# Second block: convolution in even and odd times on TensorE, and two heads on split rows

## The edit

The program keeps a second copy of the convolution's input, in which one half of the partitions holds the even times of 64 channels and the other half the odd times. A product over 128 rows with a 128x128 matrix of taps then does two taps for 64 channels and both parities of 128 outputs. All 31 taps of block 2 become 16 shifts x 2 halves of channels, 32 products of 128 columns. Of blocks 0 and 1, taps 0 to 23 stay on VectorE and taps 24 to 30 become 4 shifts x 2 halves each, 16 products of 128 columns. ScalarE makes the paired copy (4 instructions), copies the shared sums back into order (4), and writes block 2 in 4 instructions where it was 1; VectorE adds the shared sums in 1. One more load of 1 MB per layer brings the taps of blocks 0 and 1. The scores of a pair are now two products over 64 rows each, one on rows 0 to 63 and one on rows 64 to 127, into two banks, and the keys are kept once, without zeros; GpSimd no longer clears the two key buffers.

```diff
         def window_scores(i):
+            if i < 3:
+                for side in range(2):
+                    for t in range(NT):
+                        pe.matmul(W.scores(b, i, t)[:, side, :], b.ident_b[:, :], b.neg_b[:, 1, S * t:S * t + P * W.tiles(i, t)],
+                                  start=(t == 0), stop=False)
             for t in range(NT):
                 out, n, ts = W.scores(b, i, t), P * W.tiles(i, t), slice(t * P, t * P + P)
-                if i < 3:
-                    neg = b.neg_b[:, 1, S * t:S * t + n].unsqueeze(1).broadcast_to([P, 2, n])
-                    pe.matmul(out, b.ident_b[:, :], neg, start=True, stop=False)
-                    last = pe.matmul(out, W.q[:, i, ts], W.k[:, :, 0:n], start=False, stop=True)
-                else:
-                    last = pe.matmul(out, W.mq[:, i - 3, ts], W.mk[:, i - 3, :, :], start=True, stop=True)
+                for side, rows in enumerate(HALF_ROWS):
+                    q, k = (W.q[rows, i, ts], W.k[rows, 0:n]) if i < 3 else (W.mq[rows, i - 3, ts], W.mk[rows, i - 3, :])
+                    last = pe.matmul(out[:, side, :], q, k, start=(i >= 3 and t == 0), stop=(t == NT - 1))
...
-        others = iter(range(31))
+        others = iter([(k, s, g) for k in range(3) for s in range(0 if k == 2 else SHIFTS - SHARED, SHIFTS) for g in range(2)])
...
+                if k == 2 and first:
+                    pe.wait_ge(*at("second", l))
+                    pe.wait_ge(*at("d_taps", l))
...
-                i = pe.matmul(ps[:, 4, 0:S], b.tap_diagonal(j), yp[:, 2, j:j + S], start=(j == 0), stop=(j == 30))
+                c = g * P + (S if k == 1 else 0)
+                i = pe.matmul(ps[:, 4, c:c + P], b.taps_of(k, s, g), yt[:, k, g, s:s + P], start=(first and k != 1),
+                              stop=(end and k != 0))
...
-        third_channel(3)
+        third_channel(8)
...
-        third_channel(31)
+        third_channel(48)
...
+        act.wait_ge(*at("glu", l))
+        act.wait_ge(*at("pair_zeros"))
+        for g in range(2):
+            for q in range(2):
+                i = act.activation(pair_rows(b)[HALF_ROWS[q], :, g, 15:143],
+                                   yp[HALF_ROWS[g], :, 30:286].rearrange("p k (n q) -> p q k n", q=2)[:, q, :, :], ACT.Copy)
+        i.then_inc(*mark("pair_rows", l))
...
+        act.wait_ge(*at("second_sum", l))
+        sums = ps[:, 4, :].rearrange("p (k g n) -> p k g n", k=2, g=2)
+        for g in range(2):
+            for q in range(2):
+                i = act.activation(shared_sums(b)[HALF_ROWS[g], :, :].rearrange("p k (n q) -> p q k n", q=2)[:, q, :, :],
+                                   sums[HALF_ROWS[q], :, g, :], ACT.Copy)
+        i.then_inc(*mark("second", l))
         memory_queries()
...
-        run_taps(15)
+        run_taps(12)
         soft(2)
-        run_taps(11)
+        run_taps(9)
         soft(3)
         sink_arguments()
         lows(u0 + L_MK + 3)
-        run_taps(6)
+        run_taps(5)
         soft(4)
...
+        dve.wait_ge(*at("second", l))
+        for ch in range(2):
+            dve.wait_ge(*at("tap", l, VECTOR_TAPS - 1, ch))
+        dve.tensor_tensor(yc[:, 0:2, :], yc[:, 0:2, :], shared_sums(b), ALU.add).then_inc(*mark("taps", l))
```

More of the change, by code:

```diff
@@ L1 @@
 from contextlib import ExitStack
+import itertools
 import concourse.bass as bass
@@ L38 @@
 LAYER, N_LAYER = _columns([
-    ("conv_w", 93), ("conv_b", 3), ("ln_g", 3),
+    ("conv_w", 93), ("conv_b", 3), ("conv_b2", 2), ("ln_g", 3),
     ("ln_b", 3), ("sinks", 6), ("mq_g", 2), ("mk_g", 2), ("qk_g", 512)])
@@ L118, in __init__ @@
         self.pos_i = sb("pos_i", [P, NT], I32)
+        self.pairs = sb("pairs", [P, 3 * 286])
         self.ps = ctx.enter_context(nc.psum_tensor("ps", [P, 8, 512], F32))
@@ L167, in ptb, with taps_of @@
         return self.arena[:, {"at": 1, "xa": 13, "sw": 8}[tag[:2]], :]
-    def tap_diagonal(self, j):
-        return self.tmp.rearrange("p a n -> p (a n)")[:, P * j:P * j + P]
+    def taps_of(self, block, s, g):
+        if block == 2:
+            at = P * (2 * s + g)
+            return self.tmp.rearrange("p a n -> p (a n)")[:, at:at + P]
+        j = 2 * SHARED * block + 2 * (s - SHIFTS + SHARED) + g
+        place, at = ((5, P * j) if j < 8 else (15, 512 + P * (j - 8)) if j < 12 else ((j - 12) // 2, 768 + P * (j % 2)))
+        return self.arena[:, place, at:at + P]
     def by_head(self, col, heads):
@@ L277, in __init__ @@
         self.q = flat[:, 0:768].rearrange("p (k n) -> p k n", k=3)
-        self.k = flat[:, 768:1280].rearrange("p (s n) -> p s n", s=2)
+        self.k = flat[:, 768:1024]
         self.mq = flat[:, 1280:1792].rearrange("p (k n) -> p k n", k=2)
-        self.mk = b.arena[:, 15, :].rearrange("p (k s n) -> p k s n", k=2, s=2)
+        self.mk = b.arena[:, 15, 0:512].rearrange("p (k n) -> p k n", k=2)
         self.v = b.arena[:, 4, 0:260].rearrange("p (t h c) -> p t h c", t=NT, c=65)
@@ L290, in scores @@
     def scores(self, b, pair, t):
-        n = P * self.tiles(pair, t)
-        return b.ps[:, 2 * (pair % 2) + t, 0:2 * n].rearrange("p (s n) -> p s n", s=2)
+        at, n = t * P * self.tiles(pair, 0), P * self.tiles(pair, t)
+        return b.ps[:, 2 * (pair % 2):2 * (pair % 2) + 2, at:at + n]
     def tiles(self, pair, t):
@@ L320, in conv_views, with pair_rows, shared_sums, by_parity @@
     return z6, yp, ya, yc, lt
+HALF_ROWS = (slice(0, 64), slice(64, 128))
+SHIFTS, SHARED = 16, 4
+VECTOR_TAPS = 2 * (SHIFTS - SHARED)
+def pair_rows(b):
+    return b.pairs.rearrange("p (k g n) -> p k g n", k=3, g=2)
+def shared_sums(b):
+    return b.ff[:, 0:2, :]
+def by_parity(ap):
+    return ap.rearrange("p (n q) -> p q n", q=2)
 def tensor_program(nc, b, M):
@@ L763, in tensor_program @@
         W = Window(b)
-        _, yp, _, yc, lt = conv_views(b)
+        _, _, _, yc, lt = conv_views(b)
+        yt = pair_rows(b)
         qr = b.slot2(0)
@@ L835, in window_product @@
             last.then_inc(*mark("pv", tag, i))
-        others = iter(range(31))
+        others = iter([(k, s, g) for k in range(3) for s in range(0 if k == 2 else SHIFTS - SHARED, SHIFTS) for g in range(2)])
         def third_channel(n):
             for _ in range(n):
-                j = next(others, None)
-                if j is None:
+                k, s, g = next(others, (None, None, None))
+                if s is None:
                     return
-                if j == 0:
-                    pe.wait_ge(*at("glu", l))
-                    pe.wait_ge(*at("d_diag", l))
+                first, end = s + g == (0 if k == 2 else SHIFTS - SHARED), (s, g) == (SHIFTS - 1, 1)
+                if k == 2 and first:
+                    pe.wait_ge(*at("second", l))
+                    pe.wait_ge(*at("d_taps", l))
+                if k == 0 and first:
+                    pe.wait_ge(*at("pair_rows", l))
+                    pe.wait_ge(*at("d_shared", l))
                     pe.wait_ge(*at("vcopy", tag, 1))
                     pe.wait_ge(*at("hrow", f"mq{l}", 1))
-                i = pe.matmul(ps[:, 4, 0:S], b.tap_diagonal(j), yp[:, 2, j:j + S], start=(j == 0), stop=(j == 30))
-                if j == 30:
+                c = g * P + (S if k == 1 else 0)
+                i = pe.matmul(ps[:, 4, c:c + P], b.taps_of(k, s, g), yt[:, k, g, s:s + P], start=(first and k != 1),
+                              stop=(end and k != 0))
+                if end and k == 1:
+                    i.then_inc(*mark("second_sum", l))
+                if end and k == 2:
                     i.then_inc(*mark("third_sum", l))
@@ L875, in tensor_program @@
         window_turned(0)
-        third_channel(2)
+        third_channel(4)
         window_turned(1)
@@ L886, in tensor_program @@
         memory_columns("mq", qr[:, :, 512:768])
-        third_channel(4)
+        third_channel(6)
         pe.wait_ge(*at("mqcol", l))
         window_scores(3)
-        third_channel(2)
+        third_channel(3)
         window_turned(2)
-        third_channel(4)
+        third_channel(6)
         window_product(2)
         window_scores(4)
-        third_channel(2)
+        third_channel(3)
         window_turned(3)
-        third_channel(3)
+        third_channel(5)
         rows_turned(SWA)
@@ L1353, in scalar_program, with load_taps @@
         act.dma_start(b.par[:, 0:N_LAYER], d["layer_par"][l]).then_inc(*landed("d_par", l))
-        def load_diagonals(dn):
+        def load_taps(dn):
             if dn == 0:
                 act.wait_ge(*at("hlo", fa, FF2_UPS - 1))
-                act.dma_start(b.tmp.rearrange("p a n -> p (a n)")[:, 0:31 * P], d["tap_diagonals"][l]).then_inc(*landed("d_diag", l))
-        feed_forward(fa, u0 + L_FFA, True, mx, load_diagonals)
+                act.dma_start(b.tmp[:, :, :], d["third_taps"][l].rearrange("p (a n) -> p a n", a=8)).then_inc(*landed("d_taps", l))
+        feed_forward(fa, u0 + L_FFA, True, mx, load_taps)
```

(50 more changed lines are left out.)

## The program it belongs to

```python
def conv_module(u, w_dw, b_dw, ln_g, ln_b):
    a, gate = jnp.split(u, 2, axis=-1)
    y = a * jax.nn.sigmoid(gate)
    y = lax.conv_general_dilated(
        y, w_dw[:, None, :], window_strides=(1,),
        padding=[(CONV_WIDTH_2 - 1, 0)],
        dimension_numbers=('NWC', 'WIO', 'NWC'),
        feature_group_count=CONV_CH) + b_dw
    y = layer_norm(y, ln_g, ln_b)
    return jax.nn.silu(y)
...
    scores = jnp.einsum('bnqhgd,bnkhd->bnhgqk', qb, kw).astype(jnp.float32) * (Dh ** -0.5)
...
    scores = jnp.einsum('bshd,bmhd->bhsm', q, mk).astype(jnp.float32) * (Dh ** -0.5)
```

## Where the time went without the edit

| | before |
|---|---|
| median of 3 runs | 1690.99 us (1690.9 to 1691.06) |
| profiled execution, its own time | 1691.0 us |
| span of that execution in the trace | 1689.7 us |
| TensorE busy | 1664.4 us, 99% |
| VectorE busy | 1225.6 us, 73% |
| ScalarE busy | 871.5 us, 52% |
| GpSimd busy | 178.5 us, 11% |
| share of PE in the chain that ended last | 90% |
| granted TensorE clock | 1.00 |

### Its profile

The page is one execution under the profiler, slowest core; times in us unless marked ns, Lnnn a source line. Parts: engine busy times, 40 slices in busy tenths (PEclk is TensorE's granted clock), DMA queues, the critical chain, the costliest instruction groups (busy, mean ns, idle before and its releaser), DMA issues.

```text
span 1689.7 us, 24298 instructions
## 1 busy us (share of the span) xinstructions
PE 1664.4 (99%) x10144; PEld 1477.7 (87%) x10144; DVE 1225.6 (73%) x1486; ACT 871.5 (52%) x1052; POOL 178.5 (11%) x167
## 2 busy tenths in 40 slices
PE   7999999999999999999999999999999999999998
PEld 6889998888999888888889898888888899898887
DVE  7986477665756777677767977778787668787763
ACT  6556455444545455455544554556555545465552
POOL 0401010011101001200022110003200021010002
PEclk9999999999999999999999999999999999999999
DMA  8444245455434565555554225555555645145551
GB/s 335 152 147 175 101 175 194 181 197 202 159 116 162 188 218 181 204 178 194 204 213 173 100 103 189 182 197 201 185 197 178 244 162 178 47 175 177 197 177 48
DMA packets 41726, 295.15 MB, mean 175 GB/s; under 512 B 4752, under 2 KB 5008, under 8 KB 7056
## 3 DMA queue, kind: packets, MB, share of 16 engines
q1 hardware_dynamic: 39456, 282.61, 46.7%
q10 hardware_dynamic: 2160, 10.98, 1.6%
HBM read 292.52 MB, written 1.05 MB: 174 GB/s over the span
## 4 chain that ended last, share of the span: by engine, by line
PE 90%; DVE 5%; ACT 2%; POOL 1%; issue 1%; DMA 0%; ACTq 0%; POOLq 0%
PE ps L342 38%; PE ps L341 19%; PE ps L330 4%; PE ps L332 4%; PE ps L331 4%; PE ps L339 4%; PE ps L375 2%; PE ps L376 2%; PE ps L377 2%; DVE w_lo L1499 2%; PE ps L340 2%; PE ps L849 2%; PE ps L833 1%; PE ps L499 1%; ACT w_hi L975 1%
## 5 line engine op out<-in xcount | busy, mean ns | idle before, releaser
L1499 DVE TENSOR_TENSOR w_lo<-raw,w_hi 128x2048 fp32r<-128x2048 f32 x268 | 612.0, 2286 | 201.3 <-ACT w_hi L975 197.6
L342 PE MATMUL ps<-xT,w_hi 128*128 128x512 f32 x1736 | 619.3, 396 | 0.0
L975 ACT ACTIVATE w_hi<-raw 128x2048 fp32r<-128x2048 f32 x268 | 509.9, 1904 | 184.4 <-PE ps L342 114.8
L341 PE MATMUL ps<-xT,w_lo 128*128 128x256 f32 x1736 | 484.7, 279 | 0.0
L342 PE MATMUL ps<-hT,w_hi 128*128 128x512 f32 x1147 | 405.2, 397 | 0.0
L342 PEld LDWEIGHTS ps<-xT,w_hi 128*128 128x128 f32 x1736 | 326.3, 188 | 67.4
L341 PEld LDWEIGHTS ps<-xT,w_lo 128*128 128x128 f32 x1736 | 327.8, 189 | 11.3
L341 PE MATMUL ps<-hT,w_lo 128*128 128x256 f32 x1147 | 321.4, 280 | 1.4 <-DVE hT L1689 1.4
L342 PEld LDWEIGHTS ps<-hT,w_hi 128*128 128x128 f32 x1147 | 215.4, 188 | 50.1
L341 PEld LDWEIGHTS ps<-hT,w_lo 128*128 128x128 f32 x1147 | 216.4, 189 | 4.7 <-DVE hT L1689 2.7
L1027 ACT ACTIVATE tmp<-ps 128x512 f32<-128x512 f32 x120 | 72.0, 600 | 254.3 <-PE ps L342 254.3
(11 more groups left out here) (271 smaller groups left out, 2033.9 us busy)
## 6 DMA issues: line engine op xcount, KB each, us to landing
raw<-weights_dram SPq DMA_DIRECT2D x264, 1024.0 KB, 4.8
tmp<-tap_diagonals_dram ACTq DMA_DIRECT2D x2, 1984.0 KB, 8.4
raw<-weights_dram SPq DMA_DIRECT2D x4, 768.0 KB, 4.2
tmp<-mem_dram ACTq DMA_DIRECT2D x2, 1024.0 KB, 6.9
x<-x_in_dram SPq DMA_DIRECT2D x2, 512.0 KB, 5.5
raw<-weights_dram SPq DMA_DIRECT2D x2, 512.0 KB, 6.9
arena<-mem_dram ACTq DMA_DIRECT2D x1, 1024.0 KB, 9.6
arena<-pool_mat_dram ACTq DMA_DIRECT2D x1, 1024.0 KB, 6.2
```

What stands on the lines that cost most here:

```text
L341: pe.matmul(ps[:, bank, 0:S], lo, src[:, k, 0, :], start=False, stop=False)
L342: return pe.matmul(ps[:, bank, :].rearrange("p (a n) -> p a n", a=2), hi, src[:, k, :, :], start=False, stop=last)
L975: act.activation(b.hi(u, slice(0, width(u))), b.raw(u, slice(0, width(u))), ACT.Copy).then_inc(*mark("hi", u))
L1499: dve.tensor_tensor(b.lo(u, cs), b.raw(u, cs), b.hi(u, cs).bitcast(F32), ALU.subtract).then_inc(*mark("lo", u))
```

## Expected

TensorE was taken to bound the second block's mixer, VectorE close behind. Per layer 3.0 (convolution) + 3.0 (scores) - 1.3 (waits), less some 0.5 for hand-overs, is 4.2 us, 8.4 us in both: 1682.6 us, range 1678.5 to 1687.

## Measured

About level: a run takes 0.47% less time than it did.

| | before | after |
|---|---|---|
| median | 1691.01 us (1690.9 to 1691.06, 4 runs) | 1683.49 us (1683.4 to 1683.54, 4 runs) |
| ratio | | 0.9953, 95% interval 0.9942 to 0.9965 |
| span in the trace | 1689.7 us | 1682.2 us |
| TensorE busy | 1664.4 us | 1657.2 us |
| VectorE busy | 1225.6 us | 1215.7 us |

What follows compares the result with a forecast made beforehand.

Steps and rivals of the forecast that it cites:

- TensorE sets the pace, VectorE follows close: Second block's mixer, 955 to 975 us: TensorE busy all the time, VectorE 97%; shorter TensorE counts as others keep up.
- The convolution saves 3.0 us per layer: Convolution on TensorE: 31 products of 256 columns, 13.4 us, become 48 of 128 columns, 10.4 us per layer.
- The scores save 3.0 us per layer if the halves of the rows overlap: Pair scores on TensorE: by the lower record cost, a memory pair saves 0.86 us, a window pair 0.4 us.
- the forecast's least price of 0.11 us per record: TensorE records: twelve of only 65 columns take 1.52 us, so about 0.11 us each is the least, not passed.
- Hand-overs cost 0.5 us per layer: Allowance in the per-layer sum: some 0.5 us for hand-overs, taken off the savings.
- Without overlap the scores save nothing, 1685.5 us: Pair scores: if products on different row halves do not overlap, they save nothing; time near 1685.5 us.
- TensorE waits 1 us per layer for the normalized rows and 0.3 us for the copies of the shared sums: Mixer: TensorE, up to 3.5 us ahead, waits about 1 us for VectorE's rows, 0.3 us for ScalarE's four copies.
- The feared slower case: Half-row products don't overlap, switches cost extra, TensorE waits every pair: 4 us per layer net loss, 1695 us; slower 0.03.

## Afterwards

### Why the prediction was right, and which of its terms were off

The forecast was 1682.6 us (1678.5 to 1687) and the measurement 1683.49 us: 7.5 us gained where 8.4 us were forecast. The main cause is less work on TensorE in the second block's two mixers, where TensorE was busy nearly without a gap (all of 955 to 975 us in the first): the stretch from the first pair to the convolution's variance fell from 51.03 to 47.24 us in each, twice 3.79 us. The paired convolution alone gave 3.9 us (1687.11 us), and the scores on split rows 3.6 us on top. That the total came so near owes something to errors that offset each other: per layer the overlap saved 0.7 us more than forecast and the waits cost 0.7 us less, while the hand-overs cost 1.4 us more and the convolution saved 0.3 us less.

- TensorE sets the pace, VectorE follows close: right. With 14 taps per layer left out on VectorE alone, the kernel took 1690.98 us against 1691.01 us. With TensorE's change whole and those 14 taps back on VectorE it took 1687.82 us, so over half of the gain hung on VectorE getting shorter too, though that was worth nothing by itself.
- The convolution saves 3.0 us per layer: mis-sized a little. A product of 128 columns costs 0.223 us (nine in 2.01 us), not 0.217, so 48 of them cost 10.7 us and the saving is 2.7 us.
- The scores save 3.0 us per layer if the halves of the rows overlap: the mechanism was right and the size too low. Two records, one on each half, start 7 ns apart and together take what one takes alone, 0.216 us at 256 columns. That is the forecast's least price of 0.11 us per record. At 128 columns two take 0.11 us together, 0.05 us each, where the forecast held that 0.11 us per record is not passed (its own row, 12 records in 1.52 us, is 0.13 us; later groups of that kind, 12 in 1.29 us, give 0.11). Without hand-overs a memory pair went from 1.72 to 0.86 us and a window pair from 1.29 to 0.64 us, 3.7 us per layer.
- Hand-overs cost 0.5 us per layer: mis-sized, and the largest miss. Each change between the shapes costs about 0.2 us, and TensorE goes to 64-row products and back five times per layer, 1.9 us (from one window pair to the next, over a mask, the way back costs only 0.1 us). 1.0 us of it lies inside the groups of eight records, which take 1.06 and 0.85 us where 0.86 and 0.64 us would do. 0.3 us lies in the mask products ahead of the window pairs: four take 0.43 us, the last of them 0.20 us instead of 0.11. The other 0.6 us lies in the neighbours; comparing the changed kernel with the one whose scores are on full rows, 0.78 against 0.67 us for six records, twice, 1.00 against 0.89 us for eight, 2.98 against 2.87 us for the memory tile behind the first two pairs, 1.38 against 1.29 us for the value products ahead of one memory pair, and 1.54 against 1.44 us for the group ahead of the other.
- Without overlap the scores save nothing, 1685.5 us: wrong. With both heads on the same 64 rows the kernel took 1690.45 us. Eight such records took 1.50 us where the full-row form takes 1.29 us, and 1.92 us where it takes 1.72 us. In the middle of a group each costs the same as on full rows, 0.216 us at 256 columns; what the forecast left out is the hand-overs. Its 1685.5 us is 1691.0 us less about 2.75 us per layer, the convolution's 3.0 us less the wait for the copies, with nothing for them; the 1.9 us per layer stays when the overlap goes.
- TensorE waits 1 us per layer for the normalized rows and 0.3 us for the copies of the shared sums: the places were right, the first size was not. The first wait was 0.34 us: counted from the opening transposes, TensorE would have been there 2.3 us earlier than before, not up to 3.5 us, and VectorE was ready 1.9 us earlier. The second was about 0.3 us, 0.19 us at the four transposes ahead of the bank's next product and 0.10 us in the group behind them, whose first record holds TensorE for 0.21 us instead of 0.11.

The Trainium skill, page TensorEngine Tiling (Array Packing), section Tiling Modes, says that changing the tiling mode drains TensorE, while tiles of one mode run in parallel. The traces agree with both: 0.1 us more on the last record ahead of a change and 0.1 us more on the first one behind it, and 1.06 us against 1.92 us for a memory pair.

The sum, per layer, 2.7 + 3.7 - 1.9 - 0.3 - 0.3 = 3.9 us, is within 0.1 us of the 3.8 us by which the stretch became shorter. The distances between whole groups give the same: from the start of a pair's mask, or of its scores, to the start of what follows, a window pair went from 1.62 to 1.29 us and a memory pair from about 1.75 to 1.06 us, 2.4 us per layer, and the neighbours took back 0.6 us.

The feared slower case, where half-row products do not overlap and cost extra, is what the kernel with both heads on the same rows showed in part: the cost of each switch is real, and without the overlap it takes the gain to 0.6 us, not to a loss. The 1695 us given for that case does not follow from its own terms: 4 us per layer more than is saved would be 1699 us.

What stays open: why a change between the shapes costs 0.2 us and not more or less. The first record behind a wait shows 0.1 us too (0.213 us instead of 0.112 us behind the wait for the copies), so an engine that runs empty and starts again would fit, but no run here separates it. The scores' split without the new convolution was not run.

### What to carry to other kernels

Where one engine is busy without a gap, count its work by the distance between starts and take that as the gain, then check how far the second engine is behind: here relieving VectorE gave 0.0 us alone, and leaving it as it was took back 4.3 of 7.5 us. Splitting zero-padded products of two heads into half-row products paid here when the two lay on different halves of the array and followed each other, and did not when they shared a half. Putting several such pairs together, which no run here tried, should save more, since each change between the shapes costs about 0.2 us: half of what the overlap saved here went into changes.

### What the runs showed of the hardware that was not expected

- Two float32 products over 64 rows each, on rows 0 to 63 and 64 to 127 into two banks and issued by turns, overlap fully: their records start 7 ns apart, and two of 256 columns take 0.216 us together.
- Two such records of 128 columns take 0.11 us together, 0.05 us each.
- On the same 64 rows a record costs what it costs over all 128 rows: 0.216 us at 256 columns, 0.112 us at 128.
- A change between 64-row and 128-row float32 products costs TensorE about 0.2 us, in either direction: 0.1 us on the last record ahead of it and 0.1 us on the first one behind it. With eight records between two changes, a memory pair takes 1.06 us instead of 0.86 us.
